# FFN gate and up: one product of 512 columns for the high weights, the bank's second half copied by ScalarE and added by VectorE

### What is the reference?

```python
D_MODEL, SEQ, DEPTH, D_FF = 1024, 256, 2, 2816

def _swiglu(h, w_gate, w_up, w_down):
    return (jax.nn.silu(h @ w_gate) * (h @ w_up)) @ w_down

def first_block(...):
    for i in range(DEPTH):
        x = x + 0.5 * _swiglu(_rmsnorm(x, ffn1_norm[i]), ffn1_w_gate[i], ffn1_w_up[i], ffn1_w_down[i])
        ...
        x = x + 0.5 * _swiglu(_rmsnorm(x, ffn2_norm[i]), ffn2_w_gate[i], ffn2_w_up[i], ffn2_w_down[i])

def second_block(...):
    for l in range(DEPTH):
        ...
        h = rmsnorm(x, norm_ffn_g[l])
        gu = jnp.einsum('bsd,df->bsf', h, w_ffn_in[l])
        g_ff, u_ff = gu[..., :D_FF], gu[..., D_FF:]
        g_ff = causal_dwconv(g_ff, ffn_conv_w[l], ffn_conv_b[l])
        x = x + jnp.einsum('bsf,fd->bsd', jax.nn.silu(g_ff) * u_ff, w_ffn_out[l])
```

### Which lines change?

The high and the low part of x lie side by side in one tile. In gate and up, the high weights meet both in one product of 512 columns that fills a whole bank; the low weights meet the high part in a product of 256 columns that goes into the bank's second half. So a half has 8 products of 512 columns and 8 of 256. ACT copies the second half of the bank to SBUF (`low_part`), and DVE adds it to the first half before what it did until now. The copies stand in ACT's order behind the rounding of a weight half, ahead of the wait for SiLU or for the product. For the first two halves of an FFN they stand in one place, ahead of `roots`.

```diff
-        xT_hi = sb("xT_hi", [P, KC, L], F32R)
-        xT_lo = sb("xT_lo", [P, KC, L], F32R)
+        xT = sb("xT", [P, KC, 2, L], F32R)
+        xT_hi, xT_lo = xT[:, :, 0, :], xT[:, :, 1, :]
...
             def ffn(st, l, f, s0):
+                def low_part(j, i):
+                    act.wait_ge(half_used[st].sem, half_used[st].due(l, s0 + 4 * j + i + 1))
+                    A(low[st][:, i, :], psA[:, i, L:2 * L], ACT.Copy).then_inc(f_low[st].sem, 1)
...
                         if j:
                             round_half(st, l, s0 + 4 * j + i + AHEAD)
+                            low_part(j, i)
...
                         if j:
                             round_half(st, l, s0 + 4 * j + 2 + i + AHEAD)
+                        low_part(j, 2 + i)
                         act.wait_ge(f_prod[st].sem, f_prod[st].due(l, NF * f + n + 1))
                         A(hT_hi[:, n, :], hfull[:, i, :], ACT.Copy).then_inc(f_hi[st].sem, 1)
...
+                    dve.wait_ge(f_low[1].sem, f_low[1].due(l, 4 * (n // 2) + i + 1))
+                    V.tensor_tensor(ps, ps, low[1][:, i, :], ALU.add).then_inc(ch.sem, 1)
+                    dve.wait_ge(ch.sem, ch.step(l))
...
+                            dve.wait_ge(f_low[0].sem, f_low[0].due(l, 2 * NF * f + 4 * j + i + 1))
+                            ps = psA[:, i, 0:L]
+                            V.tensor_tensor(ps, ps, low[0][:, i, :], ALU.add).then_inc(ch.sem, 1)
+                            dve.wait_ge(ch.sem, ch.step(l))
...
-                        dve.wait_ge(half_used[st].sem, half_used[st].due(l, s0 + 4 * j + 2 + i + 1))
+                        dve.wait_ge(f_low[st].sem, f_low[st].due(l, 2 * NF * f + 4 * j + 2 + i + 1))
+                        ps = psA[:, 2 + i, 0:L]
+                        V.tensor_tensor(ps, ps, low[st][:, 2 + i, :], ALU.add).then_inc(ch.sem, 1)
+                        dve.wait_ge(ch.sem, ch.step(l))
...
+            def project_wide(st, l, s, bank, q=None):
+                pe.wait_ge(lo_done[st].sem, lo_done[st].due(l, s + 1))
+                hi, lo = split_half(w_hi, s, "A"), split_half(w_lo, s, "A")
+                for kc in range(KC):
+                    if q is not None and kc % 2 == 0:
+                        pe.wait_ge(n_lo[st].sem, n_lo[st].due(l, 4 * q + kc // 2 + 1))
+                    nc.tensor.matmul(bank[:, 0:2 * L], hi[:, kc, :], xT[:, kc, :, :].rearrange("p a n -> p (a n)"),
+                                     start=kc == 0, stop=kc == KC - 1, skip_group_check=True)
+                    ins_ = nc.tensor.matmul(bank[:, L:2 * L], lo[:, kc, :], xT_hi[:, kc, :], start=False, stop=kc == KC - 1,
+                                            skip_group_check=True)
+                ins_.then_inc(half_used[st].sem, 1)
...
-                        project_T(st, l, s0 + 4 * j + i, psA[:, i, 0:L], q if j == 0 and i == 0 else None)
+                        project_wide(st, l, s0 + 4 * j + i, psA[:, i, :], q if j == 0 and i == 0 else None)
```

More of the change, by code:

```diff
@@ L235, in emit @@
         hfull = at("hfull", 46, [P, 2, L])
+        low = [at("low_st1", 79, [P, 4, L]), at("low_st2", 60, [P, 4, L])]
         xn = at("xn", 87, [P, RB, D])
@@ L348, in emit @@
         n_lo = pair("norm_lo", 12, 8)
+        f_low = pair("ffn_low", 4 * NF, 2 * NF)
         f_conv = pair("ffn_conv", 0, NF)
@@ L601, in ffn @@
                             round_half(st, l, s0 + 1 + AHEAD)
+                            low_part(0, 0)
+                            low_part(0, 1)
                             roots(st, l, f)
@@ L970, in ffn @@
                             n = 2 * j + i
+                            dve.wait_ge(f_low[0].sem, f_low[0].due(l, 2 * NF * f + 4 * j + i + 1))
+                            ps = psA[:, i, 0:L]
+                            V.tensor_tensor(ps, ps, low[0][:, i, :], ALU.add).then_inc(ch.sem, 1)
+                            dve.wait_ge(ch.sem, ch.step(l))
                             if n == 0:
                                 dve.wait_ge(root_out[st].sem, root_out[st].due(l, f + 1))
-                            dve.wait_ge(half_used[st].sem, half_used[st].due(l, s0 + 4 * j + i + 1))
-                            V.tensor_tensor(gs[:, i, :], psA[:, i, 0:L], root_row[:, :], ALU.mult).then_inc(f_gate[st].sem, 1)
+                            V.tensor_tensor(gs[:, i, :], ps, root_row[:, :], ALU.mult).then_inc(f_gate[st].sem, 1)
                     if j == 2:
@@ L1572, in ffn @@
                             pe.wait_ge(f_prod[st].sem, f_prod[st].due(l, NF * f + 2 * (j - 1) + i + 1))
-                        project_T(st, l, s0 + 4 * j + 2 + i, psA[:, 2 + i, 0:L])
+                        project_wide(st, l, s0 + 4 * j + 2 + i, psA[:, 2 + i, :])
                     if st == 0 and f == 0:
```

### What did one profiled run look like?

The page is one execution under the profiler, slowest core; times in us unless marked ns, Lnnn a source line. Parts: engine busy times, 40 slices in busy tenths (PEclk is TensorE's granted clock), DMA queues, the critical chain, the costliest instruction groups (busy, mean ns, idle before and its releaser), DMA issues.

```text
span 2262.7 us, 39208 instructions
## 1 busy us (share of the span) xinstructions
PE 2143.0 (95%) x14719; PEld 1943.9 (86%) x14719; DVE 959.9 (42%) x1647; ACT 1039.4 (46%) x1500; POOL 1522.8 (67%) x664
## 2 busy tenths in 40 slices
PE   6999998989999999998989996999899989999999
PEld 6997777879989997777979986989899888898997
DVE  3551366434203552366334203273487025444760
ACT  5443416445436443426445433436454444456442
POOL 5887424538887787525538885757688867576886
PEclk9999999999999999998999998999999999999999
DMA  6655323015555655313015564434455545344553
GB/s 216 218 181 186 102 67 113 1 57 187 185 185 156 216 186 168 113 56 113 1 57 187 183 211 141 154 114 149 155 180 187 192 158 160 110 166 143 187 186 130
DMA packets 250736, 331.19 MB, mean 146 GB/s; under 512 B 9024, under 2 KB 224938, under 8 KB 250026
## 3 DMA queue, kind: packets, MB, share of 16 engines
q1 hardware_dynamic: 250074, 326.19, 44.5%
q0 software_dynamic: 464, 2.37, 0.3%
HBM read 327.48 MB, written 1.05 MB: 145 GB/s over the span
## 4 chain that ended last, share of the span: by engine, by line
POOL 37%; PE 31%; issue 28%; ACT 2%; DVE 2%; POOLq 0%; DMA 0%; ACTq 0%; DVEq 0%
POOL w_lo L872 35%; PE psA L397 5%; PE psA L399 5%; PE psA L398 5%; PE psB L397 3%; PE psB L399 3%; PE psB L398 3%; PE psA L1615 2%; PE psB L1638 1%; PE psB L1645 1%; POOL Mm_even L864 1%; POOL Mm_odd L864 1%; PE psA L1730 1%; ACT w_hi L545 0%; POOLq L871 0%
## 5 line engine op out<-in xcount | busy, mean ns | idle before, releaser
L872 POOL TENSOR_TENSOR w_lo<-raw,w_hi 128x1024 fp32r<-128x1024 f32 x600 | 1453.3, 2440 | 670.4 <-ACT w_hi L545 668.7
L397 PE MATMUL psA<-xT_hi,w_lo 128*128 128x256 f32 x3296 | 950.2, 288 | 33.4 <-DVE xT_lo L922 16.7
L398 PE MATMUL psA<-xT_lo,w_hi 128*128 128x256 f32 x3296 | 937.6, 284 | 0.0
L399 PE MATMUL psA<-xT_hi,w_hi 128*128 128x256 f32 x3296 | 937.6, 284 | 0.0
L545 ACT ACTIVATE w_hi<-raw 128x1024 fp32r<-128x1024 f32 x600 | 628.7, 1051 | 398.9 <-PE psB L399 235.8
L397 PEld LDWEIGHTS psA<-xT_hi,w_lo 128*128 128x128 f32 x3296 | 637.4, 193 | 45.7 <-issue 27.6
L398 PEld LDWEIGHTS psA<-xT_lo,w_hi 128*128 128x128 f32 x3296 | 637.6, 193 | 2.9 <-issue 2.9
L399 PEld LDWEIGHTS psA<-xT_hi,w_hi 128*128 128x128 f32 x3296 | 637.4, 193 | 0.0
L998 DVE TENSOR_TENSOR hT_lo<-hfull,hT_hi 128x256 fp32r<-128x256 f32 x132 | 222.0, 1714 | 1.9 <-ACT hT_hi L619 1.1
L397 PE MATMUL psB<-w_hi,hT_lo 128*128 128x512 f32 x528 | 209.1, 396 | 0.5 <-POOL w_lo L872 0.5
L398 PE MATMUL psB<-w_lo,hT_hi 128*128 128x512 f32 x528 | 208.8, 396 | 0.0
(11 more groups left out here) (385 smaller groups left out, 2353.3 us busy)
## 6 DMA issues: line engine op xcount, KB each, us to landing
raw<-in_w_in SPq DMA_DIRECT2D x78, 1024.0 KB, 5.3
raw<-in_ffn_w_gate SPq DMA_DIRECT2D x44, 1024.0 KB, 5.3
raw<-in_ffn_w_up SPq DMA_DIRECT2D x44, 1024.0 KB, 5.4
raw<-in_ffn_w_down SPq DMA_DIRECT2D x44, 1024.0 KB, 4.9
raw<-in_w_ffn_in SPq DMA_DIRECT2D x44, 1024.0 KB, 5.1
raw<-in_w_ffn_out SPq DMA_DIRECT2D x22, 1024.0 KB, 4.8
raw<-in_w_out SPq DMA_DIRECT2D x16, 1024.0 KB, 4.9
raw<-in_w_branch_da SPq DMA_DIRECT2D x4, 1024.0 KB, 5.3
```

Of the source, the lines that this page charges most:

```text
L397: nc.tensor.matmul(o, a_lo, b_hi, start=start, stop=False, skip_group_check=skip)
L398: nc.tensor.matmul(o, a_hi, b_lo, start=False, stop=False, skip_group_check=skip)
L399: return nc.tensor.matmul(o, a_hi, b_hi, start=False, stop=stop, skip_group_check=skip)
L872: nc.gpsimd.tensor_tensor(split_half(w_lo, n, kind), raw_half(n, kind), split_half(w_hi, n, kind).bitcast(F32), ALU.subtract)\
```

### How long did it take before?

| | us |
|---|---|
| time, median of 3 runs (range) | 2258.21 (2257.7 to 2264.07) |
| time of the profiled execution | 2264.5 |
| its span in the profile | 2262.7 |
| PE busy | 2143.0 (95%) |
| POOL busy | 1522.8 (67%) |
| ACT busy | 1039.4 (46%) |
| DVE busy | 959.9 (42%) |

### What happened to the run time?

The edit cost 2.6% of the run time.

The changed kernel takes 2320.41 us (median of 4 runs, 2310.7 to 2327.55) against 2257.95 us of the kernel before: a ratio of 1.0264, 95% interval 1.0237 to 1.0292. It is slower by 62 us. The profiled execution took 2310.7 us, the fastest of the four, with a span of 2308.9 us at a mean granted PE clock of 0.976 (before 2264.5, 2262.7 and 0.978).

A forecast was written before the change was run, and what follows sets the result against it. An ACT-DVE chain was to bound gate and up, hiding PE's saving: four FFNs lose 35 us, two second-stack FFNs 86, together 121 over 2257.95 us; a little off gives 2370 us, range 2295 to 2425.

The forecast's parts named there:

- PE's saving: Gate and up: a half of 8 wide and 8 narrow products takes 2.78 us, 0.1 less; about 25 us over 264 halves.
- The chain: Gate and up: ACT and DVE alternate, 12.3 us a group in the first stack, about 15.4 in the second.
- the pair of hT_lo: Gate and up, each group: two hT_lo steps on DVE, 3.9 us together before, taken as 3.6 us.
- a little off: Unsized deduction from the summed loss, as hT_lo may be shorter when POOL idles.
- The way to the other side: Gate and up: hT_lo under 1 us a pair, chain within PE's 11.1 us in both stacks, 2233 us; faster given 0.08.

### Why was the prediction right on the side, and where its sum was off?

**The main cause.** The change lost because it ties ACT and DVE into one alternating chain: DVE's add needs ACT's copy, and the copy stands in ACT's order behind SiLU or the product's rounding and behind a weight rounding of 1.04 us. The weight roundings, which POOL and then PE need, stand in the same chain. In the second stack this chain takes 13.93 us a group (four weight halves, two of gate and two of up), where PE needed 11.52 before and 11.09 with wide products, so PE stood idle for 22 of 140 us. As many copies and adds of the same size with the tie cut took 2256.89 us instead of 2320.41; with neither copies nor adds the kernel took 2238.12, and with narrow products and the tied copies and adds 2331.23.

**PE's saving** was predicted as 0.1 us a half, about 25 us in all. It is there: with the wide products alone a half took 2.77 us, where 2.78 was reckoned, and the kernel was 22 us faster than before. The prediction took it to be hidden in the changed kernel everywhere; in the second FFN of a layer it comes through, 2.8 us each.

**The chain.** The prediction named the chain (rounding, copy, add, then SiLU or the product's rounding, and round again) and priced its links, and these held. Without hT_lo, DVE's subtraction for the low part of the product, it reckoned 8.7 us a group in the first stack and 11.8 in the second; measured 10.68 - 1.84 = 8.84 and 13.93 - 1.84 = 12.09.

**The term that was mis-sized is the pair of hT_lo in each group.** The prediction put it at 3.6 us, from 3.9 us in one group of before, and took only "a little off" in case POOL idles. It measured 1.84 us. With that in its place the prediction's own sum gives 10.5 us for the first stack's chain, not 12.3, and 13.6 for the second's, not 15.4; measured 10.68 and 13.93. So the second stack lost 53 us, where 86 were predicted, and the second FFN of a layer lost nothing, as its chain is shorter than PE's 11.3 us.

Why it shrank is seen beside POOL. Timeline of POOL, first before (four instructions in one row), then after:

```profile
2111.97 9.87 POOL L872 TENSOR_TENSOR w_lo<-raw,w_hi 128x1024 fp32r<-128x1024 f32 x4 [1.17 <-ACT w_hi L545]
```

```profile
2147.01 2.41 POOL L882 TENSOR_TENSOR w_lo<-raw,w_hi 128x1024 fp32r<-128x1024 f32 x1 [0.36 <-ACT w_hi L547]
2149.76 2.54 POOL L882 TENSOR_TENSOR w_lo<-raw,w_hi 128x1024 fp32r<-128x1024 f32 x1 [0.34 <-ACT w_hi L547]
```

Before, POOL ran four halves without a pause; the trace's single records end at 2114.33, 2116.74, 2119.29 and 2121.84. The pair of hT_lo began at 2115.70, and its two instructions ended at 2117.02 and 2119.57, each 0.28 us behind the end of a POOL instruction. After, the pair began at 2148.20, POOL's instruction ended at 2149.42 and the next began at 2149.76; the first hT_lo ended in that gap, at 2149.70, again 0.28 us behind, and the second followed in its own 0.42 us. This holds throughout: in the six profiled kernels 488 of 792 hT_lo lasted longer than 0.6 us, and every one of them ended 0.28 or 0.29 us behind the end of a POOL instruction. So the length of hT_lo depends on whether POOL pauses beside it, not on how busy POOL is on the whole. In the alternating chain POOL pauses (the 0.36 and 0.34 us above, in which it waits for ACT's rounding), and so the chain shortens itself. With the copy put ahead of the weight rounding (2293.34 us) POOL ran three halves in one go again, hT_lo was back at 3.47 us, and of 2.82 us saved a group only 1.25 were left.

The Trainium skill, "SBUF — State Buffer", section "SBUF: two separate sides", says that VectorE (in an operation with two SBUF inputs) and GpSimd (in one that reads SBUF) take a shared pair of ports by an exclusive lock, held for the whole instruction. The traces agree: hT_lo reads two tiles of SBUF and lasted from 0.41 to 2.68 us before, while DVE's product with one input in PSUM (`hfull`) stayed between 0.407 and 0.423.

**The first FFN of a layer** lost 6.6 us a layer, where the prediction's sum gave 8.8 for every FFN of the first stack. That the two are near each other is chance. Its plain groups took 10.68 us, less than before. But DVE also works out the argument (`farg`) of a filter there, in three groups:

```profile
97.47 1.84 DVE L1017 TENSOR_TENSOR hT_lo<-hfull,hT_hi 128x256 fp32r<-128x256 f32 x2
99.23 0.53 DVE L1047 TENSOR_SCALAR farg<-psB,cols 64x256 f32<-64x256 f32 x1
...
103.63 0.42 DVE L986 TENSOR_TENSOR psA<-psA,low_st 128x256 f32<-128x256 f32 x1
```

Up to the next add that is 103.63 - 99.23 = 4.4 us, and in a chain without slack it adds all of itself: 10.68 + 4.4 = 15.08, and the trace has groups of 15.03 and 15.04. The prediction did not look at this work. Before, such groups were also longer than the rest, but by less than 1 us in the first layer, since DVE had slack (it waited 49 us for PE in that FFN). The granted clock was 0.99 over this FFN of the changed kernel: it fell to 1.2 GHz once, for about 3 us, behind an idle stretch of PE of 3.5 us.

**The way to the other side** (hT_lo under 1 us a pair, the chain within PE's pace in both stacks, 2233 us) did not come about: hT_lo is at 1.84 us, and the second stack's chain is 12.1 us even without it.

### What carries over to other kernels?

A helper step that passes from one in-order engine to another is priced by what stands ahead of it in that engine's order, at each turn, not by its own 0.4 us; add up one round of the ring and compare it with the pace of the bound engine, in each stage by itself. VectorE's operation with two SBUF inputs beside a busy GpSimd had no fixed price here (0.41 to 2.68 us): see whether GpSimd pauses, and expect the price to move when the order changes. A saving on the bound engine is worth measuring alone first: here 22 us were there to be had, and the added copies and adds took back 19 even without the tie.

### What did the runs show of the hardware that I had not expected?

VectorE's hT_lo (two SBUF inputs, 256 columns) had a median of 1.81 us before and 0.42 us after, at the same size and with GpSimd's busy time nearly the same (1522.8 and 1516.7 us); what had changed was where GpSimd's pauses fell beside it. Whenever it took longer than 0.6 us, it ended 0.28 or 0.29 us behind the end of a GpSimd instruction, in all 488 cases of six profiled kernels.

With the copy put ahead of the rounding, the second FFN of the first layer ran in groups of 11.31 us and that of the second layer in groups of 11.09, with the same instructions, PE busy throughout and a granted clock of 1.00. In the changed kernel both came to 11.31 in their late groups, in the run with the wide products alone 11.09. What decides between the two was not found.
